# An expert layer's V side: from gathered rows to a dense product for two of three token blocks

## The chip, the cores and the metric

The kernel runs on one core of one Trainium2 chip, all in float32. The metric is device time in microseconds (us) of one execution.

## The reference, cut to what matters

One layer of a streaming encoder for 384 tokens of 2048 numbers. Two kinds of attention and two layer norms are the same before and after the change. What the change touches is the last part, an expert layer: for each token 8 heads score 128 + 128 keys, choose 16 of 128 x 128 = 16384 experts, and

```python
def peer_block(xb, w_q, subkeys, u_tab, v_tab):
    ...
    u = u_tab[eidx]                                   # (tokens, 8, 16, 2048)
    act = jax.nn.gelu(jnp.einsum('nd,nhkd->nhk', xb, u), approximate=False) * g
    return jnp.einsum('nhk,nhkd->nd', act, v_tab[eidx])
```

so that each token reads 128 rows of 8 KB from the table U and 128 rows from the table V (each 16384 x 2048, 134 MB). The result is added to alpha times the token's row and layer-normed.

## The kernel before

**Blocks.** The 384 tokens are three blocks of 128, one token on each partition. Block 0 goes first through the output projection, the first layer norm (LN1), the queries and the choice of experts; blocks 1 and 2 follow together as a second group, whose output projection (`project_out`, line 931) and queries (`project_query`, line 958) run while block 0's experts are under way.

**The expert layer.** A group g is one head of one block; there are 24, in the order of the blocks. For each of its 16 picks k, GpSimd issues two indirect DMAs, `gather_u` (line 454) and `gather_v` (line 462). Each brings one row of 8 KB to each of 128 partitions, 1 MB together. U rows have 4 buffers (`u_row`), V rows 4 (`v_row`). VectorE multiplies a U row with the token's row and sums it (`dot`, line 1383). After 16 dots ScalarE takes the gelu (line 700) and VectorE multiplies it with the gate (`weigh`, line 1396). ScalarE writes each coefficient column onto a diagonal (`spread`, line 709), and TensorE multiplies that diagonal matrix with the V row in four matmuls of 512 columns, which add up in PSUM (`add_rows`, line 1036). The sum of a block starts from alpha times its rows (`start_block`, line 1028).

**The choice.** `choose` on VectorE finds the top 16 of a pair of heads (lines 1282 to 1374): four calls for block 0, four for blocks 1 and 2 together. All but the first are interleaved with the dots of a group, two dots at each point where the choice waits for itself.

**Order.** Everything is in the order of the code on each engine. GpSimd's queue takes gathers of V for group g and of U for group g + 1 in turn, and each waits for its buffer: U for the dot four rows back, V for the matmuls four rows back. SyncE's queue brings weights (`w_out`, `w_q`, 1 MB each, two buffers for the second group) as TensorE frees them, and stores the result. `ln2` (lines 1417 to 1433) ends each block.

Of the kernel before, what the change touches and what calls it, by code (L numbers as in the profile page):

```python
# [31 lines left out]
P = 128  # L32
D = 2048
DT = D // P
NB = 3
# [19 lines left out]
U_SLOTS = V_SLOTS = 4  # L55
DIAGS = V_SLOTS
# [9 lines left out]
def build(nc, x_t, x_rows, w_heads, kd_cache, ks_cache, vd_cache, vs_cache, w_out, lam_vecs, subln,  # L66
          ln1, ln2, w_q, subkeys, peer_u, peer_v, y_out, kd_out, ks_out, v_out):
    ctx = ExitStack()
    with ctx:
# [74 lines left out]
        diag = cut(DIAGS * P).rearrange("p (s n) -> p s n", s=DIAGS)  # L144
        spare = [cut(ROW), cut(ROW)]
        normed = cut(D)
        u_row = w_slot[0:U_SLOTS]
        v_row = [arena[:, 3, :], arena[:, 0, :]] + spare

        wq_slot = w_slot[4:6] + spare  # L150
        w_pair = w_slot[4:6]

        ident = sb("ident", [P, P])
        ident_alpha = sb("ident_alpha", [P, P])
        mean_mat = sb("mean_mat", [P, P])
        zeros = sb("zeros", [P, 256])
        dist = sb("dist", [P, 2, 256])
        stick_mask = sb("stick_mask", [P, 5 * P])
# [38 lines left out]
        dots = sb("dots", [P, K])  # L197
        gelu = sb("gelu", [P, K])
        coef = sb("coef", [P, HEADS, K])
# [33 lines left out]
        def sems(name):  # L233
# [4 lines left out]
        pair_loaded = [sem(f"pair_loaded{i}") for i in range(2)]  # L238
# [13 lines left out]
        u_dotted, gelu_ready, coef_ready, diag_ready, v_added = (  # L252
            sem("u_dotted"), sem("gelu_ready"), sem("coef_ready"), sem("diag_ready"), sem("v_added"))
# [10 lines left out]
        POOL_CONSTS = 35  # L264

        def x1_chunk(b, n):
            return x1[:, b, :].rearrange("p (n c) -> p n c", n=4)[:, n, :]

# [10 lines left out]
        def _(sp):  # L279
# [75 lines left out]
            for i in range(2):  # L355

                sp.wait_ge(query_done[0], 3 * 4 + i + 1)
                sp.dma_start(w_pair[i], w_out[i]).then_inc(pair_loaded[i], 16)
            with sp.Fori(1, 8) as n:
                for i in range(2):  # L360
                    sp.wait_ge(wo_used[1], (n - 1) * 2 + i + 1)
                    sp.dma_start(w_pair[i], w_out[n * 2 + i]).then_inc(pair_loaded[i], 16)
            for i in range(2):
                sp.wait_ge(wo_used[1], 14 + i + 1)
                sp.dma_start(w_pair[i], w_q[i]).then_inc(pair_loaded[i], 16)

            sp.wait_ge(ln1_done[1], 4 * 2)
            sp.dma_start(ln_rows[:, :, :], ln2).then_inc(ln_loaded, 16)
            with sp.Fori(1, 8) as n:
                for i in range(2):  # L370
                    sp.wait_ge(query_done[1], (n - 1) * 2 + i + 1)
                    sp.dma_start(w_pair[i], w_q[n * 2 + i]).then_inc(pair_loaded[i], 16)
            for b in range(NB):
                for half in range(2):
                    cols = slice(half * D // 2, (half + 1) * D // 2)
                    sp.wait_ge(y_ready, 4 * b + 2 * half + 2)
                    sp.dma_start(y_out[b][:, cols], normed[:, cols]).then_inc(y_stored, 16)
# [4 lines left out]
        def _(pool):  # L382
# [21 lines left out]
            const(pool.memset(ident_alpha[:, :], 0.0))  # L404
            hide(ident_alpha[:, :], ALPHA, [[-1, P]], 0, 1, ALU.not_equal)
# [42 lines left out]
            def take_idx(dst, g):  # L448
                pool.tensor_copy(dst, expert[:, g, :]).then_inc(idx_copied, 1)

            def gather_u(g, k, par):

                wait_apart(pool, "pool", u_dotted, g * K + k + 1)
                pool.indirect_dma_start(  # L454
                    out=u_row[k % U_SLOTS], out_offset=None, in_=peer_u,
                    in_offset=bass.IndirectOffsetOnAxis(ap=idx_u[:, par, k:k + 1], axis=0),
                ).then_inc(u_loaded[k % U_SLOTS], 16)

            def gather_v(g, k, par):

                wait_apart(pool, "pool", v_added, g * K + k + 1)
                pool.indirect_dma_start(  # L462
                    out=v_row[k % V_SLOTS], out_offset=None, in_=peer_v,
                    in_offset=bass.IndirectOffsetOnAxis(ap=idx_v[:, par, k:k + 1], axis=0),
                ).then_inc(v_loaded[k % V_SLOTS], 16)

            def step(g, par, last=False):

                if not last:

                    if not (isinstance(g, int) and g == 0):
                        wait_apart(pool, "pool", u_dotted, g * K + U_SLOTS)
                    take_idx(idx_u[:, 1 - par, :], g + 1)
                if not (isinstance(g, int) and g < 2):
                    wait_apart(pool, "pool", v_added, (g - 1) * K + V_SLOTS)
                take_idx(idx_v[:, par, :], g)
                wait_apart(pool, "pool", idx_copied, g * 2 + (2 if last else 3))
                for k in range(K):
                    gather_v(g, k, par)
                    if not last:  # L480
                        gather_u(g + 1, k, 1 - par)


            pool.wait_ge(gates_ready[0], 1)
            pool.wait_ge(wo_used[0], 4 * 4)
            take_idx(idx_u[:, 0, :], 0)
            pool.wait_ge(idx_copied, 1)
            for k in range(K):
                gather_u(0, k, 0)

# [1036 lines left out]
```

## Time and profile before

| | us |
|---|---|
| median of 3 runs | 2740.8 |
| lowest and highest run | 2735.05, 2741.23 |
| span of the profiled execution (its first to its last instruction) | 2737.7 |
| of it TensorE busy | 2306.9 |
| VectorE busy | 1334.3 |
| GpSimd busy | 909.5 |
| ScalarE busy | 455.4 |
| DMA over the span | 961.17 MB, 351 GB/s |

The profile is of one execution and gives no time of its own beside the span, which lies 3.1 us under the median and within the runs. Engine times are sums of busy time over stages with different limits. The granted clock of TensorE is given as a share of its upper level: 1.00 is 2.4 GHz, 0.50 is 1.2 GHz.

### The profile page before, as it was taken

The page shows a single profiled execution, that of the slowest core. Times are in us where ns is not written, and L with a number is a line of the kernel's source. Part 1 is how long each engine was busy: PE and PEld are TensorE (multiplying, and loading weights), DVE is VectorE, ACT ScalarE, POOL GpSimd, SP SyncE. Part 2 cuts the span into 40 slices and gives each one's busy share as a digit, 9 for nine tenths or more (in the row PEclk, how much of TensorE's full clock was granted, in tenths as well). Part 3 has the DMA queues.
Part 4 walks back from the last instruction along what each step waited for, and adds up shares of the span by engine and source line. Part 5 has one row for each costly group of instructions (what it writes and reads, how often), then busy time and mean ns, then how long its engine had stood idle before and what let it go on. Part 6 is the DMA issues. An engine that isn't in the chain of part 4 may idle for free.

```text
span 2737.7 us, 24751 instructions
## 1 busy us (share of the span) xinstructions
PE 2306.9 (84%) x8236; PEld 1340.1 (49%) x8236; DVE 1334.3 (49%) x1910; ACT 455.4 (17%) x901; POOL 909.5 (33%) x879
## 2 busy tenths in 40 slices
PE   8999999899889887999997777777777777777778
PEld 8999999749334333655553222322232332223323
DVE  3333343255745545466578644444445444444441
ACT  3333344321011011001111100000001011111101
POOL 2000000001544354444444444434343544444441
PEclk9999999999999999999999999999999999999998
DMA  6433343468999999999998999999999999999996
GB/s 248 157 138 134 136 154 128 196 230 315 404 422 389 392 422 422 421 422 388 422 394 340 409 422 422 422 422 422 422 422 422 413 422 422 421 422 422 422 422 220
DMA packets 134185, 961.17 MB, mean 351 GB/s; under 512 B 15232, under 2 KB 15360, under 8 KB 22016
## 3 DMA queue, kind: packets, MB, share of 16 engines
q0 software_dynamic: 112256, 811.65, 71.8%
q1 hardware_dynamic: 21888, 149.04, 14.4%
q8 instruction: 18, 0.29, 0.0%
q14 instruction: 23, 0.19, 0.0%
HBM read 951.19 MB, written 9.44 MB: 351 GB/s over the span
## 4 chain that ended last, share of the span: by engine, by line
DMA 42%; PE 42%; issue 7%; DVE 5%; POOL 2%; ACT 1%; POOLq 0%; DVEq 0%; ACTq 0%; SPq 0%
DMA scratch<-peer_v,idx_v 31%; PE bank L1036 17%; DMA arena<-peer_u,idx_u 11%; PE bank L931 4%; PE bank L809 3%; PE bank L810 3%; PE bank L813 3%; PE bank L958 3%; PE bank L831 2%; PE bank L827 2%; PE bank L828 2%; PE bank L898 1%; DVE arena L1383 1%; POOL arena L454 1%; POOL arena L462 1%
## 5 line engine op out<-in xcount | busy, mean ns | idle before, releaser
L1383 DVE CUSTOM_DVE_ANT_0 arena<-arena,x 128x2048 f32<-128x2048 f32 x384 | 879.1, 2292 | 917.9 <-DMA arena<-peer_u,idx_u 912.2
L1036 PE MATMUL bank<-arena,scratch 128*128 128x512 f32 x1536 | 719.3, 617 | 190.1 <-DMA arena<-peer_v,idx_v 126.3
L1036 PE MATMUL bank<-scratch 128*128 128x512 f32 x1536 | 699.5, 601 | 166.4 <-DMA scratch<-peer_v,idx_v 163.6
L1036 PEld LDWEIGHTS bank<-arena,scratch 128*128 128x128 f32 x1536 | 291.7, 196 | 605.7 <-issue 447.1
L1036 PEld LDWEIGHTS bank<-scratch 128*128 128x128 f32 x1536 | 282.3, 190 | 577.3 <-issue 412.4
L454 POOL DMA_INDIRECT arena<-peer_u,idx_u x384 | 434.0, 1130 | 197.9 <-issue 119.6
L462 POOL DMA_INDIRECT arena<-peer_v,idx_v x192 | 219.2, 1142 | 609.9 <-PE bank L1036 492.3
L709 ACT ACTIVATE scratch<-ident,coef 128x128 f32<-128x128 f32 x384 | 146.3, 399 | 1261.9 <-PE bank L1036 1230.1
L462 POOL DMA_INDIRECT scratch<-peer_v,idx_v x192 | 210.2, 1095 | 373.0 <-PE bank L1036 354.0
L1105 DVE TENSOR_TENSOR arena_rounded<-arena,w_high 128x1024 fp32r<-128x1024 f32 x96 | 114.1, 1226 | 266.4 <-ACT w_high L533 266.4
L931 PE MATMUL bank<-arena 128*128 128x512 f32 x384 | 180.5, 625 | 25.7 <-DVE x L1218 22.2
L809 PE MATMUL bank<-x_high,w_high 128*128 128x384 f32 x512 | 178.6, 349 | 13.4 <-DVE arena_rounded L1099 11.7
L810 PE MATMUL bank<-arena_rounded,w_high 128*128 128x384 f32 x512 | 172.1, 336 | 0.0
L813 PE MATMUL bank<-x_high,arena_rounded 128*128 128x384 f32 x512 | 172.1, 336 | 0.0
L958 PE MATMUL bank<-arena 128*128 128x256 f32 (+1 forms) x768 | 144.4, 348 | 2.5 <-ACT arena L653 2.3
L958 PEld LDWEIGHTS bank<-arena 128*128 128x128 f32 x768 | 127.1, 193 | 19.9 <-issue 7.5
L931 PEld LDWEIGHTS bank<-arena 128*128 128x128 f32 x384 | 75.9, 201 | 121.3 <-issue 116.0
L533 ACT ACTIVATE w_high<-arena 128x1024 fp32r<-128x1024 f32 x96 | 98.3, 1053 | 131.3 <-PE bank L810 125.3
L827 PE MATMUL bank<-w_high,x_high 128*128 128x256 f32 x384 | 110.3, 287 | 0.0
L831 PE MATMUL bank<-arena_rounded,x_high 128*128 128x256 f32 x384 | 108.6, 283 | 0.0
L828 PE MATMUL bank<-w_high,arena_rounded 128*128 128x256 f32 x384 | 108.6, 283 | 0.0
L809 PEld LDWEIGHTS bank<-x_high,w_high 128*128 128x128 f32 x512 | 97.2, 190 | 16.4 <-issue 11.7
(176 smaller groups left out, 1491.3 us busy)
## 6 DMA issues: line engine op xcount, KB each, us to landing
arena<-w_heads SPq DMA_DIRECT2D x32, 1024.0 KB, 5.0
arena<-w_out SPq DMA_DIRECT2D x32, 1024.0 KB, 4.9
arena<-w_q SPq DMA_DIRECT2D x24, 1024.0 KB, 6.8
arena<-w_heads SPq DMA_DIRECT2D x8, 2048.0 KB, 8.8
scratch<-w_q SPq DMA_DIRECT2D x8, 1024.0 KB, 6.9
arena<-peer_u,idx_u POOLq DMA_INDIRECT x384
cache<-kd_cache SPq DMA_DIRECT2D x8, 512.0 KB, 3.4
cache<-ks_cache SPq DMA_DIRECT2D x8, 512.0 KB, 4.4
```

Source lines behind the costliest of these rows:

```text
L454: pool.indirect_dma_start(out=u_row[k % U_SLOTS], out_offset=None, in_=peer_u, in_offset=bass.IndirectOffsetOnAxis(ap=idx_u[:, par, k:k + ...
L462: pool.indirect_dma_start(out=v_row[k % V_SLOTS], out_offset=None, in_=peer_v, in_offset=bass.IndirectOffsetOnAxis(ap=idx_v[:, par, k:k + ...
L809: pe.matmul(out, high, x_high[:, t, :], start=(t == 0), stop=False)
L810: mm = pe.matmul(out, high, x_low[:, t, :], start=False, stop=False)
L813: mm = pe.matmul(out, low, x_high[:, t, :], start=False, stop=(t == DT - 1))
L827: pe.matmul(out, x_high[:, t, tokens], high, start=(t == 0), stop=False)
L828: mm = pe.matmul(out, x_low[:, t, tokens], high, start=False, stop=False)
L831: mm = pe.matmul(out, x_high[:, t, tokens], w_v_low[:, t, :], start=False, stop=(t == DT - 1))
L931: mm = pe.matmul(out[:, :], mixedT[grp][:, ((g + 2) % 4) * 4 + e, i * P:(i + 1) * P], slot[:, e * 512:(e + 1) * 512], start=(g == 0 and e ...
L958: mm = pe.matmul(bank[4 + i][:, c * n:(c + 1) * n], slot[:, t * P:(t + 1) * P], x1T[grp][:, t, :], start=(t == 0), stop=(t == DT - 1))
L1036: mm = pe.matmul(bank[4 * half + j][:, :], diag[:, k % DIAGS, :], v_row[k % V_SLOTS][:, j * 512:(j + 1) * 512], start=False, stop=True, sk ...
L1383: dve.tensor_tensor_reduce(u_row[slot], u_row[slot], x1[:, b, :], 1.0, 0.0, ALU.mult, ALU.add, dots[:, k:k + 1]).then_inc(u_dotted, 1)
```

## The change

**V side of blocks 0 and 1.** Their V rows are no longer gathered. For each of the two blocks the kernel builds a matrix of 16384 coefficients for each of 128 tokens and multiplies it with the whole table V, which SyncE's queue brings in 128 tiles of 128 rows (1 MB each, four buffers). The matrix comes about token by token: VectorE writes two one-hot matrices for a token (its 128 picks against the 128 values of the second key, and against those of the first key times the coefficient), TensorE multiplies them to 128 x 128 coefficients in PSUM, and ScalarE copies four tokens at a time into a buffer ordered by expert. Block 0's matrix (8 MB) is then stored to memory and read back in 32 chunks; block 1's stays on chip. The tokens of block 0 are placed between the dots of groups 11 to 14, those of block 1 after the first dots of block 2, 12 at each dot. The product over the 128 tiles comes after both: for each tile four matmuls of 512 columns for each block.

**Block 2** still gathers its V rows, now with two buffers, 20 to 22 rows behind the U rows. VectorE adds them: row times coefficient plus the sum (`add_row`).

**Around it.** The second group's weights have four buffers. The gathers of U run alone through blocks 0 and 1. The second layer norm of all three blocks comes at the very end, from SBUF. Loops are written out.

```diff
-U_SLOTS = V_SLOTS = 4
+U_SLOTS = 4
+V_SLOTS = 2
+RING = 4
+DENSE = 2
+GROUPS_DENSE = DENSE * 8
+A_CHUNK = 4
+HOT_SLOTS = 6
+LOW_KEYS = 96
+ADD_BEHIND = K + 4
+V_BEHIND = ADD_BEHIND + V_SLOTS
...
+            sp.wait_ge(ln1_done[1], 4 * 2)
+            load_tile(0)
+            load_tile(1)
+            sp.wait_ge(half_read[1], 4 + LEAD)
+            load_tile(2)
+            load_tile(3)
+            sp.wait_ge(a_copied, 2 * P // 4)
+            sp.dma_start(a_kept[:, 0:LOW_KEYS, :], by_expert[0]).then_inc(a_spilled, 16)
+            sp.dma_start(a_kept[:, LOW_KEYS:TILES, :], by_expert[1]).then_inc(a_spilled, 16)
+            sp.wait_ge(gates_ready[1], 4)
+            sp.wait_ge(a_spilled, 32)
+            for c in range(2):
+                load_a(c)
+            for t in range(RING, TILES):
+                sp.wait_ge(tile_used, t - RING + 1)
+                load_tile(t)
+                if t % A_CHUNK == 0 and t // A_CHUNK + 1 < TILES // A_CHUNK:
+                    load_a(t // A_CHUNK + 1)
...
+            for i in range(HEADS * K):
+                g, k = i // K, i % K
+                if k == 0:
+                    pool.wait_ge(idx_copied, copies)
+                gather_u(i)
+                if k == K // 2 and g + 1 < HEADS:
+                    take_u(g + 1)
...
+                j = i - GROUPS_DENSE * K - V_BEHIND
+                if j >= V_SLOTS:
...
+                    gather_v(j)
...
+            def spread(b, i):
+                act.wait_ge(hot_used, b * P + 4 * i + 4)
+                src = bank[1 + i % 2][:, :].rearrange("p (n k) -> p n k", n=4)
+                for piece, (lo, hi) in zip(by_expert, ((0, LOW_KEYS), (LOW_KEYS, TILES))):
+                    act.activation(piece[:, :, 4 * i:4 * i + 4].rearrange("p k n -> p n k"), src[:, :, lo:hi],
+                                   ACT.Copy).then_inc(a_copied, 1)
...
-            def add_rows(g, quarter, half):
-                for k in range(4 * quarter, 4 * quarter + 4):
-                    pe.wait_ge(diag_ready, g * K + k + 1)
-                    pe.wait_ge(v_loaded[k % V_SLOTS], (g * (K // V_SLOTS) + k // V_SLOTS) * 16 + 16)
-                    for j in range(4):
-                        mm = pe.matmul(bank[4 * half + j][:, :], diag[:, k % DIAGS, :],
-                                       v_row[k % V_SLOTS][:, j * 512:(j + 1) * 512], start=False, stop=True,
-                                       skip_group_check=True)
-                    mm.then_inc(v_added, 1)
...
+            def place_token(b, n):
+                at = b * P + n
+                i = at // 4
+                if n % 4 == 0 and i >= 2:
+                    pe.wait_ge(a_copied, 2 * (i - 1))
+                pe.wait_ge(hot_ready, 2 * at + 2)
+                slot = at % HOT_SLOTS
+                pe.matmul(bank[1 + n // 4 % 2][:, n % 4 * P:(n % 4 + 1) * P], hot[:, slot, 0, :], hot[:, slot, 1, :],
+                          start=True, stop=True).then_inc(hot_used, 1)
...
+            pe.wait_ge(a_copied, 2 * DENSE * P // 4)
+            for t in range(TILES):
+                pe.wait_ge(tile_loaded[t % RING], (t // RING) * 16 + 16)
...
+                for b, coefs in enumerate((a_slot[:, c % A_SLOTS, t % A_CHUNK, :], own)):
+                    for j in range(4):
+                        mm = pe.matmul(bank[4 * b + j][:, :], coefs, v_tile[t % RING][:, j * 512:(j + 1) * 512],
+                                       start=(t == 0), stop=(t == TILES - 1), skip_group_check=True)
+                mm.then_inc(tile_used, 1)
...
+            def hot_token(b, n):
+                at = b * P + n
+                if n == 0:
+                    dve.wait_ge(picks_copied, b + 1)
+                if at >= HOT_SLOTS:
+                    dve.wait_ge(hot_used, at - HOT_SLOTS + 1)
+                slot = at % HOT_SLOTS
+                dve.tensor_scalar(hot[:, slot, 0, :], iota_row[:, :], by_pick[:, 1, n:n + 1], None, ALU.is_equal)\
+                   .then_inc(hot_ready, 1)
+                dve.tensor_scalar(hot[:, slot, 1, :], iota_row[:, :], by_pick[:, 0, n:n + 1], by_pick[:, 2, n:n + 1],
+                                  ALU.is_equal, ALU.mult).then_inc(hot_ready, 1)
+            def add_row(i):
...
+                dve.wait_ge(v_loaded[i % V_SLOTS], (i // V_SLOTS) * 16 + 16)
+                dve.scalar_tensor_tensor(out=residual2, in0=v_row[i % V_SLOTS], scalar=coef[:, g, k:k + 1],
+                                         in1=residual2, op0=ALU.mult, op1=ALU.add).then_inc(v_added, 1)
...
+            for j in range(4):
+                dots_and_choice(6 + j, 1, j)
+            dots_of(10)
+            for g in range(11, 15):
+                for k in range(K):
+                    dot(g // H, g, k)
+                    for n in range(2):
+                        hot_token(0, ((g - 11) * K + k) * 2 + n)
+            dots_of(15)
+            done = 0
+            for i in range(H * K):
+                g, k = GROUPS_DENSE + i // K, i % K
+                dot(g // H, g, k)
+                if i > 4:
+                    for n in range(done, min(done + 12, P)):
+                        hot_token(1, n)
+                    done = min(done + 12, P)
+                if i >= ADD_BEHIND:
+                    add_row(i - ADD_BEHIND)
+            weigh(HEADS - 1)
+            for i in range(H * K - ADD_BEHIND, H * K):
+                add_row(i)
+            for b in range(DENSE):
+                add_dense(b)
+            for b in range(NB):
+                ln2(b)
```

## Rows read from the trace of the kernel before

**Rows 1.** Windows: us, TensorE, loads, VectorE, ScalarE, GpSimd busy, clock, DMA share, GB/s.

```profile
651.00:726.60 75.60, 62.70 (x319) 42.23 (x319) 53.84 (x104) 5.31 (x13) 33.12 (x27) 0.94 0.98 402
1178.90:1273.00 94.10, 89.67 (x294) 53.93 (x294) 62.47 (x142) 11.53 (x24) 39.86 (x35) 1.00 1.01 422
1600.00:2000.00 400.00, 299.39 (x646) 117.01 (x644) 186.28 (x166) 31.56 (x85) 162.12 (x171) 0.99 1.01 422
2667.00:2725.00 58.00, 56.89 (x128) 24.83 (x128) 0.29 (x2) 7.42 (x18) 11.86 (x13) 0.97 0.73 257
```

**Rows 2.** Page, part 3: the software queue (packets, MB, share of 16 engines).

```profile
q0 software_dynamic: 112256, 811.65, 71.8%
```

**Rows 3.** Waits from 1700 to 2000: us in total, times, longest.

```profile
DVE arena L1383 <- DMA arena<-peer_u,idx_u: 160.6, 61, 2.7
```

**Rows 4.** Timeline of VectorE: dots back to back, and dots in the steady stretch.

```profile
1190.22 2.29 DVE L1383 CUSTOM_DVE_ANT_0 arena<-arena,x 128x2048 f32<-128x2048 f32 x1
...
1192.43 2.29 DVE L1383 CUSTOM_DVE_ANT_0 arena<-arena,x 128x2048 f32<-128x2048 f32 x1
...
1700.37 2.29 DVE L1383 CUSTOM_DVE_ANT_0 arena<-arena,x 128x2048 f32<-128x2048 f32 x1 [2.68 <-DMA arena<-peer_u,idx_u]
...
1705.35 2.29 DVE L1383 CUSTOM_DVE_ANT_0 arena<-arena,x 128x2048 f32<-128x2048 f32 x1 [2.68 <-DMA arena<-peer_u,idx_u]
```

**Rows 5.** Line 1383 by itself: ns min/median/max, first and last start us.

```profile
L1383 DVE CUSTOM_DVE_ANT_0 arena<-arena,x x384: 2228/2293/2375, 659.2 to 2664.5; 128x2048 f32<-128x2048 f32 x192
```

**Rows 6.** VectorE's busy time in line 1383 alone, in two stretches of one group each.

```profile
659.10:726.70 67.60, 36.89 (x32) 0.93 1.01 414
1179.00:1274.00 95.00, 36.59 (x32) 1.00 1.01 422
```

**Rows 7.** Instructions by line and shape: busy us, mean ns, idle before.

```profile
L1175 DVE SCALAR_TENSOR_TENSOR scratch<-scratch,lam_inv 128x256 f32<-128x256 f32 x16 | 7.7, 479 | 0.0
...
L1204 DVE SCALAR_TENSOR_TENSOR arena<-arena,gain 128x512 f32<-128x512 f32 x6 | 4.5, 752 | 0.2
...
L1168 DVE TENSOR_SCALAR scratch<-scratch,row_inv 128x128 f32<-128x128 f32 x8 | 2.2, 280 | 0.0
```

**Rows 8.** Timeline of VectorE: three scalar operations in a row (256, 128, 256 columns).

```profile
347.15 0.81 DVE L1168 TENSOR_SCALAR scratch<-scratch,row_inv 128x256 f32<-128x256 f32 x3
```

**Rows 9.** Timeline of TensorE; each f32 matmul leaves two records.

```profile
646.35 1.44 PE L970 MATMUL bank<-cache 128*128 x8
...
748.74 7.03 PE L931 MATMUL bank<-arena 128*128 128x512 f32 x16
755.61 7.03 PE L1036 MATMUL bank<-arena,scratch 128*128 128x512 f32 x16
...
2667.95 8.83 PE L1036 MATMUL bank<-arena,scratch 128*128 128x512 f32 x16 [2.16 <-ACT scratch L709]
```

**Rows 10.** DMA queues from 670 to 678, both loaded: packets, MB, share.

```profile
q1 hardware_dynamic: 236, 1.73, 51.9%
q0 software_dynamic: 233, 1.65, 49.4%
```

**Rows 11.** DMA issues by line: count, KB each, median us to landing.

```profile
arena<-w_out SPq DMA_DIRECT2D x32, 1024.0 KB, 4.9
```

**Rows 12.** Timeline of GpSimd: issue of a gather alone, and two beside back-to-back dots.

```profile
662.29 0.94 POOL L454 DMA_INDIRECT arena<-peer_u,idx_u  x1 [5.25 <-DVE dots L1383]
...
1193.33 2.21 POOL L454 DMA_INDIRECT arena<-peer_u,idx_u  x1 [3.43 <-DVE dots L1383]
...
1197.08 2.11 POOL L454 DMA_INDIRECT arena<-peer_u,idx_u  x1 [0.30 <-issue]
```

**Rows 13.** Timeline of the end: block 2's ln2 on VectorE, and SyncE's stores.

```profile
2724.88 2.49 DVE L1417 BATCH_NORM_STATS2 stats<-bank 128x6 f32<-128x512 f32 x4 [57.50 <-PE bank L1036]
...
2732.08 2.99 SPq L377 DMA_DIRECT2D y_out<-scratch  x2
...
2734.01 0.69 DVE L1432 TENSOR_TENSOR scratch<-scratch,ln_rows 128x512 f32<-128x512 f32 x1
```

More of the change, by code:

```diff
@@ L352, in _ @@
                     sp.dma_start(wq_slot[i], w_q[j * 4 + i]).then_inc(wq_loaded[i], 16)
[L355 to L365, printed above, removed]
@@ L368, in _ @@
+            sp.wait_ge(tile_used, TILES - 2)
             sp.dma_start(ln_rows[:, :, :], ln2).then_inc(ln_loaded, 16)
[L369 to L372, printed above, removed]
             for b in range(NB):
@@ L467, in step @@
[L467 to L481, printed above, removed]
@@ L499, in _ @@
[L499 to L511 removed]
+                    out=v_row[i % V_SLOTS], out_offset=None, in_=peer_v,
@@ L514, in _ @@
+            for j in range((HEADS - GROUPS_DENSE) * K - V_BEHIND, (HEADS - GROUPS_DENSE) * K):
+                if j % K == 0:
+                    take_v(GROUPS_DENSE + j // K)
+                    copies += 1
+                    pool.wait_ge(idx_copied, copies)
+                gather_v(j)
         @block.scalar
@@ new lines, in queries @@
+            def queries(j):
+                for i in range(2):
+                    copy_query(1, j, i)
+                for i in range(2):
+                    copy_keys(1, j, i)
+            queries(0)
+            activate(5)
+            for j in range(3):
+                queries(j + 1)
+                gate_numerators(1, j)
+                activate(6 + j)
+            gate_numerators(1, 3)
+            activate(9)
+            activate(10)
+            act.wait_ge(gates_ready[1], 4)
+            copy_picks(0)
@@ L782, in _ @@
+            for g in range(11, 15):
+                for i in range(8):
+                    spread(0, (g - 11) * 8 + i)
+                activate(g)
+            activate(15)
+            copy_picks(1)
+            act.wait_ge(a_spilled, 32)
+            for i in range(P // 4):
+                spread(1, i)
+            for g in range(16, HEADS):
+                activate(g)
+            for b in range(NB):
+                ln2_scale(b)
         @block.tensor
@@ L1052, in _ @@
             pe.wait_ge(diff_normed, 6)
[L1053 to L1061 removed]
+            for i in range(16):
+                n, g = i // 4, i % 4
+                pe.wait_ge(ring_loaded[i % RING], (i // RING) * 16 + 16)
+                if g == 0 and n >= 2:
+                    pe.wait_ge(residual_ready[1], (n - 1) * 2)
+                project_out(1, g, wq_slot[i % RING], out_banks(n))
             for i in range(2):
@@ new lines, in turn_picks @@
+            def turn_picks(b):
+                groups = slice(b * H, (b + 1) * H)
+                pe.wait_ge(coef_ready, (b + 1) * H)
+                if b:
+                    pe.wait_ge(picks_copied, b)
+                else:
+                    pe.wait_ge(residual_ready[1], 8)
+                for s, picks in enumerate((picked_keys[:, 0, groups, :], picked_keys[:, 1, groups, :],
+                                           coef[:, groups, :])):
+                    mm = pe.transpose(bank[0][:, s * P:(s + 1) * P], picks.rearrange("p g k -> p (g k)"), ident[:, :])
+                mm.then_inc(picks_turned, 1)
@@ L1413, in ln2, with add_dense @@
+            def add_dense(b):
+                dve.wait_ge(tile_used, TILES)
+                for j in range(4):
+                    dve.scalar_tensor_tensor(out=x1_chunk(b, j), in0=x1_chunk(b, j), scalar=ALPHA,
+                                             in1=bank[4 * b + j][:, :], op0=ALU.mult, op1=ALU.add)\
+                       .then_inc(dense_added, 1)
             def ln2(b):
-                half = b % 2
-                dve.wait_ge(v_added, (b + 1) * H * K + V_SLOTS)
+                rows = last_rows[b]
```

358 lines of the change are left out of this document (167 added, 191 removed).

## The prediction

> **What bounds the kernel now.** The view by stretches comes first. From 1600 to 2000, a stretch of the long steady part, the DMA engines are busy all the time and move 422 GB/s, while TensorE works 299 of 400 us, VectorE 186 and GpSimd 162 [rows 1]. The software queue alone carries 811.65 MB [rows 2], nearly all of it the 768 gathers of 1 MB. The timeline shows the pace: 4.98 us from dot to dot, in which one row of U and one of V arrive [rows 4], so 2.49 us for each MB. 1.0486 MB at 422 GB/s is 2.485 us; I call that a unit. VectorE's waits say the same: 160.6 us in 300 for U rows, never more than 2.7 at a time [rows 3]. The transfers set the time from the first dot at 659.2 to the last at 2664.5 [rows 5]; the last 16 V rows are then TensorE's (56.89 of 58 us [rows 1]), and ln2 with its store ends it [rows 13].
>
> **The change: traffic.** 256 gathers of V go; 128 tiles come, and block 0's matrix is 8 units out and 8 in. That is 112 units less, 278 us, and the most that there is to win if the queue stayed full. It doesn't: in blocks 0 and 1 only U is left, with four buffers, so VectorE has to keep pace there. I therefore add up four stages.
>
> **Stage 1, first dot to the end of block 1's dots.** A dot that waits for nothing takes 2.21 us [rows 4], less than a unit. The choice is what is left of VectorE's busy time when the dots are taken out: 53.84 - 36.89 = 17 us for block 0 (its residual included) and 62.47 - 36.59 = 26 for the later ones [rows 1, 6].
> - Group 0 lasted 67.5 us [rows 6] before any V row was due, and keeps that.
> - Groups 1 and 2: VectorE 37 + 17 = 54 us; 16 U rows and some 8 weights are 24 units, 60. Two of 60: 120.
> - Groups 3, 4 and 5 have little but dots: 16 units are 40 us. Residual 2, the part of LN1 that the four filled buffers don't hide 8, four weights 10: together 140.
> - Groups 6 to 9, one later choice each: 36.6 + 26 + 2 for small waits and the two new copies of picks, 64.5; four make 258. The transfers, 20 units or 50 us, are hidden.
> - Group 10: 40.
> - Groups 11 to 14, two tokens after each dot, four one-hot operations. Such an operation takes 0.28 us by itself [rows 7], and three in a row with more columns take 0.81 [rows 8]; I take 0.25. 64 times 2.21 + 1.0 is 205.
> - Group 15: 16 units of U and 8 of the matrix going out, 60.
>
> The sum is 890. Lower bound: VectorE's work alone, 566 for dots, 155 for choices, 64 for tokens, about 12 for LN1: some 800. Upper bound: 950, if every bare group goes at 2.53 us a row (below) and the weights are not overlapped. Stage 1 ends at 659 + 890 = 1549.
>
> **Stage 2, block 1's tokens.** 16 dots 35 us, 256 one-hot operations 64, the last copy some 3: 102. TensorE's part is hidden: four matmuls of this size take 1.44 us [rows 9], 0.36 a token against 0.5 on VectorE. So is ScalarE's, two copies for four tokens; it is busy 32 of 400 us [rows 1] and loses 256 diagonals. Bounds: 86 with operations at 0.2, and 190 if each token goes through VectorE and TensorE in turn (1.2 us: 0.5 for the one-hots, 0.72 for a matmul at half the clock). The product, which waits for the last copy, starts at 1651. Nothing but the product stands behind that wait.
>
> **Stage 3, the product beside block 2's gathers.** For one tile TensorE has eight matmuls, 16 records. 16 follow the previous 16 by 6.87 us [rows 9], so 128 tiles take 879 us. A tile with its share of the matrix needs 1.114 MB in that time, 162 GB/s. Left to move are 108 U rows, 126 V rows, 124 tiles and 7.5 units of matrix, 365.5 units: 908 us. The transfers decide, and TensorE's 879 is hidden by 29 us.
>
> The adds: 479 ns at 256 columns and 752 at 512 [rows 7], 1.07 ns a column, so 2.39 us at 2048. A dot and an add are 4.6 us, and a pair of rows gets what the tiles leave, 260 GB/s or 8.1 us. So VectorE is hidden; without the tiles a pair would come every 4.98 us, and it would still just keep up. GpSimd's queue now has an add ahead of each gather of U; VectorE does both in the same order, so that wait costs nothing while the pair takes 8 us. Last, 20 V rows remain when the dots are over. Two buffers then turn round in add 2.39, signal 0.8 (dot over at 661.5, gather at 662.29 [rows 5, 12]), issue 0.94 [rows 12] and landing 4.9, as a weight of the same size [rows 11]: 9.0 us for two rows, 4.5 instead of 2.49 each. That costs 40 more; it costs nothing if tiles are still filling the queue, and 75 if the issue is held up as well. The last add ends at 1651 + 908 + 40 = 2599.
>
> **Stage 4, the end.** The norms of blocks 0 and 1 had lain under block 2's transfers; now three stand in a row. One takes 9.8 us from 2724.88 to 2734.70, and the last store 3 more to the end of the span at 2737.7 [rows 13]. Eight residual chunks at 0.75 at most [rows 7] are 6, three norms 29.5, the store 3: 38.5, against 13 before.
>
> **The sum** is 2637.5 against a span of 2737.7. The median of the runs lies 3 us above that span, so 2640.
>
> **Two rules weighed.** The queues: with both loaded, SyncE's got 51.9% and the software queue 49.4% [rows 10]. At half of 422 a tile would arrive in 5.3 us, before TensorE needs it at 6.87. The Trainium skill (DMA: Bandwidth & Descriptors, Queues, rings and completion order) has each DMA engine take turns between the queues that have work, packet by packet; by that the tiles are never late and the sum stands.
> GpSimd: a gather's issue takes 0.94 us alone, but 2.21 and 2.11 when dots follow each other [rows 12]. The first begins at 1193.33 and is over 0.8 us after the dot that ends at 1194.72 [rows 4, 12]. Held by one dot, a U buffer's turn is dot 2.21, issue 3.0, landing 4.9: 10.1 for four rows, 2.53 each, hardly more than a unit. The Trainium skill (GPSIMD Engine Reference, Key points) says that GpSimd shares its SBUF interfaces with VectorE and contends with instructions that read two SBUF operands. Dots and adds are such, and the change makes VectorE run without gaps; by that rule each issue may be held longer than by one dot, the second rival below.
>
> **Rivals.**
> 1. *The tiles come late* (slower). If SyncE's queue got a quarter, 105 GB/s, the gathers would be over in 774 us with 77 tiles done, and the other 51 would take TensorE 350: 1124 in place of 948, and 2816 in the end. From under some 30% on, the kernel is slower than before. For it: the four tiles ask only as one is freed. Against: [rows 10]. Chance 0.08.
> 2. *Gathers held at issue* (no change). Held by two instructions, a turn is 12.6 us, 3.15 a row. The eight groups with dots alone or with weights lose 0.66 x 128 = 85, the last V rows 22: 2747. For it: [rows 12]. Against: there a boundary between two dots was enough. Chance 0.08.
> 3. *Tokens in lockstep.* Block 1's tokens need one-hots, matmul and release in turn; at 1.2 us a token instead of 0.5 they cost 90 more: 2730. Six slots speak against it; that TensorE has idled before, and starts at the lower clock, for it. Chance 0.10.
> 4. *The product at the lower clock.* 16 records took 8.83 us instead of 7.03 after a pause [rows 9]. At 1.2 GHz throughout a tile takes 13.7, the product 1758: 3450. With 75% work or more the granted clock was 0.94 to 1.00 [rows 1]. Chance 0.03.
> 5. *Better than forecast.* Stage 1 at its lower bound and the last V rows under the tiles: 2640 - 90 - 40 = 2510. The first six groups share the queue with weights, which speaks against it. Chance 0.07.
>
> **How the numbers follow.** The forecast has 0.64 and the time 2640. From 2560, halfway to rival 5, to 2730, the third rival's time, about 8 in 10 are held; stage 1 alone moves the sum by -90 to +60. A difference under 0.3%, 8 us, can't be told from none here. Faster: the forecast, the fifth and most of the third, 0.80. Same: most of the second and a little of the third, 0.07. Slower: the first, the fourth and what the first two stages may hide, 0.13.
>
> **What would show it.** In the profile after: dots of groups 6 to 9 without waits for U rows, and of groups 3, 5 and 10 about 2.5 us apart; block 2's dots from about 1549; the product from about 1651, 6.9 us a tile with the clock near 1.00; the DMA at 422 GB/s from there until the tiles end; then V rows 4 to 5 us apart, and 38 us from the last add to the end. It is wrong if TensorE waits for tiles, if dots in stage 1 wait for rows whose gather was issued late, or if VectorE waits for TensorE between one-hots.

## The result

The changed kernel takes 2715.6 us (median of 4 runs, 2712.2 to 2719.4) against 2741.0 of before (4 runs): a ratio of 0.9912, 95% interval 0.990 to 0.9924. It is faster, but by a quarter of the forecast: 0.9%, where 2640 would have been 3.7%. The time lies inside the range of 2560 to 2730, near its upper end. The profiled execution has a span of 2710.6 us against the 2637.5 of the sum; the 73 us between them are what has to be explained.

The view by stretches, cut where the forecast cut its stages; a group lasts from its first dot to the first dot of the next. The first six rows are stage 1 (groups 0 to 2, 3 to 5, 6 to 9, 10, 11 to 14, 15), then stage 2, three rows of stage 3 up to the last dot, its last V rows, and stage 4. Columns as in [rows 1].

```profile
659.30:861.40 202.10, 133.46 (x421) 68.17 (x420) 154.35 (x281) 10.33 (x18) 71.18 (x51) 0.85 0.94 380
861.40:1030.60 169.20, 79.19 (x351) 67.45 (x352) 133.57 (x189) 20.14 (x31) 81.92 (x51) 0.69 0.89 349
1030.60:1288.60 258.00, 58.61 (x262) 51.01 (x260) 240.24 (x533) 16.41 (x25) 126.57 (x68) 0.61 0.76 292
1288.60:1335.70 47.10, 0.00 (x0) 0.00 (x0) 36.72 (x35) 0.53 (x2) 29.25 (x16) 0.50 0.84 317
1335.70:1537.50 201.80, 77.50 (x253) 59.82 (x254) 200.33 (x388) 33.13 (x66) 162.52 (x69) 0.50 0.95 332
1537.50:1601.50 64.00, 0.96 (x4) 0.66 (x3) 36.85 (x36) 1.28 (x4) 36.20 (x19) 0.50 1.00 398
1601.50:1704.70 103.20, 59.45 (x259) 52.83 (x259) 95.96 (x290) 34.42 (x66) 26.15 (x20) 0.67 0.57 208
1704.70:1800.00 95.30, 95.30 (x222) 42.29 (x223) 52.88 (x40) 0.00 (x0) 46.85 (x25) 1.00 0.93 383
1800.00:2500.00 700.00, 700.00 (x1632) 309.89 (x1631) 393.23 (x265) 1.30 (x6) 314.97 (x184) 1.00 1.01 420
2500.00:2586.20 86.20, 83.90 (x196) 36.86 (x194) 51.57 (x36) 0.01 (x1) 39.08 (x20) 1.00 0.96 394
2586.20:2673.50 87.30, 0.00 (x0) 0.00 (x0) 49.31 (x23) 1.49 (x2) 20.90 (x21) 0.51 0.67 240
2673.50:2710.60 37.10, 0.00 (x0) 0.00 (x0) 29.51 (x54) 9.67 (x15) 0.00 (x0) 0.50 0.21 85
```

Against the forecast, in us:

| stretch | forecast | measured | difference |
|---|---|---|---|
| groups 0 to 2 | 187.5 | 202.1 | +15 |
| groups 3 to 5 | 140 | 169.2 | +29 |
| groups 6 to 9 | 258 | 258.0 | 0 |
| group 10 | 40 | 47.1 | +7 |
| groups 11 to 14 | 205 | 201.8 | -3 |
| group 15 | 60 | 64.0 | +4 |
| stage 2, tokens of block 1 | 102 | 103.2 | +1 |
| stage 3 up to the last dot (345.5 units) | 858 | 881.5 | +23 |
| the last 20 V rows (20 units and 40) | 90 | 87.3 | -3 |
| stage 4 | 38.5 | 37.1 | -1 |

Two things are to be seen. Where VectorE works nearly all the time (240 of 258, 200 of 202, 96 of 103 us) the sum held to a few us. That groups 6 to 9 met it exactly is luck: VectorE's work there is 240 us and not the 250 taken, its pauses 18 and not 8. Where it waits for U rows (groups 0 to 5, 10 and 15) the sum was short by 55, although over these stretches the DMA moved only 317 to 398 GB/s, not the 422 of [rows 1].

Two views answer to [rows 5] and [rows 2]: line 1383 is now line 1450, and the software queue has a third less to carry.

```profile
L1450 DVE CUSTOM_DVE_ANT_0 arena<-arena,x x384: 2228/2284/2365, 659.3 to 2583.9; 128x2048 f32<-128x2048 f32 x192
```

```profile
q0 software_dynamic: 75392, 543.20, 51.1%
q1 hardware_dynamic: 45216, 300.04, 28.2%
```

Inside group 10, where there is nothing but dots, VectorE's timeline shows clusters of four, with a gap after each:

```profile
1304.92 2.29 DVE L1450 CUSTOM_DVE_ANT_0 arena<-arena,x 128x2048 f32<-128x2048 f32 x1 [0.37 <-DMA arena<-peer_u,idx_u]
...
1307.38 2.29 DVE L1450 CUSTOM_DVE_ANT_0 arena<-arena,x 128x2048 f32<-128x2048 f32 x1 [0.16 <-DMA arena<-peer_u,idx_u]
...
1312.35 2.29 DVE L1450 CUSTOM_DVE_ANT_0 arena<-arena,x 128x2048 f32<-128x2048 f32 x1 [0.20 <-DMA arena<-peer_u,idx_u]
...
1317.37 2.29 DVE L1450 CUSTOM_DVE_ANT_0 arena<-arena,x 128x2048 f32<-128x2048 f32 x1 [2.72 <-DMA arena<-peer_u,idx_u]
```

and GpSimd's timeline of the same stretch shows issues that last up to 3 us, where [rows 12] had 0.94 and 2.2:

```profile
1307.49 3.00 POOL L524 DMA_INDIRECT arena<-peer_u,idx_u  x1 [1.71 <-DVE dots L1450]
1310.79 2.17 POOL L524 DMA_INDIRECT arena<-peer_u,idx_u  x1 [0.30 <-issue]
1313.26 2.20 POOL L524 DMA_INDIRECT arena<-peer_u,idx_u  x1 [0.30 <-issue]
1315.76 0.94 POOL L524 DMA_INDIRECT arena<-peer_u,idx_u  x1 [0.30 <-issue]
1319.94 2.98 POOL L524 DMA_INDIRECT arena<-peer_u,idx_u  x1 [3.25 <-DVE dots L1450]
```

From 1304.92 to 1317.37 a U buffer's turn is 12.45 us for four rows, 3.1 a row and not 2.53. The first issue of a cluster, from 1307.49 to 1310.49, ends 0.8 us after the dot that ends at 1309.67; the next two end 0.8 us after a dot as well. The first issue's row, the fourth after that of the dot at 1304.92, is taken up at 1317.37, 6.9 us after the issue ended. Between the clusters the DMA falls to 188 GB/s (1311.5 to 1312.5).

### The profile page after: what moved, and what is told of

Its sections match the earlier page's. It is cut to its first block and busy times, and to the rows that moved or that the text cites. A ratio compares the mean times of both kernels' runs of the same rounds, so it can differ in the third digit from the quotient of the medians.

```text
span 2710.6 us, 21134 instructions
## 1 busy us (share of the span) xinstructions
PE 1914.9 (71%) x7706; PEld 1271.9 (47%) x7706; DVE 1734.1 (64%) x2574; ACT 358.8 (13%) x632; POOL 989.2 (36%) x606
## 5 line engine op out<-in xcount | busy, mean ns | idle before, releaser
L524 POOL DMA_INDIRECT arena<-peer_u,idx_u x384 | 630.6, 1642 | 554.8 <-DVE dots L1450 473.9
L1500 DVE SCALAR_TENSOR_TENSOR scratch<-scratch,gate 128x2048 f32<-128x2048 f32 x128 | 301.0, 2351 | 413.7 <-DMA scratch<-peer_v,idx_v 413.6
L533 POOL DMA_INDIRECT scratch<-peer_v,idx_v x128 | 312.2, 2439 | 501.4 <-DVE scratch L1500 493.4
L1122 PE MATMUL bank<-masks 128*128 128x128 f32 x512 | 137.0, 433 | 307.3 <-DVE masks L1487 307.2
L1122 PEld LDWEIGHTS bank<-masks 128*128 128x128 f32 x512 | 112.8, 297 | 331.7 <-DVE masks L1487 233.3
L1139 PE MATMUL bank<-ln_rows,scratch 128*128 128x512 f32 x512 | 230.3, 592 | 1.2 <-ACT arena L775 1.2
L1139 PE MATMUL bank<-cache,arena 128*128 128x512 f32 x512 | 230.2, 592 | 0.0
L1139 PE MATMUL bank<-ln_rows,arena 128*128 128x512 f32 x512 | 230.2, 592 | 0.0
L1139 PE MATMUL bank<-cache,scratch 128*128 128x512 f32 x512 | 230.2, 592 | 0.0
L1139 PEld LDWEIGHTS bank<-cache,scratch 128*128 128x128 f32 x512 | 97.3, 190 | 122.5 <-issue 122.5
```

The source lines that it names most:

```text
L524: pool.indirect_dma_start(out=u_row[k % U_SLOTS], out_offset=None, in_=peer_u, in_offset=bass.IndirectOffsetOnAxis(ap=idx_u[:, g % 2, k:k ...
L533: pool.indirect_dma_start(out=v_row[i % V_SLOTS], out_offset=None, in_=peer_v, in_offset=bass.IndirectOffsetOnAxis(ap=idx_v[:, g % 2, k:k ...
L1122: pe.matmul(bank[1 + n // 4 % 2][:, n % 4 * P:(n % 4 + 1) * P], hot[:, slot, 0, :], hot[:, slot, 1, :], start=True, stop=True).then_inc(ho ...
L1139: mm = pe.matmul(bank[4 * b + j][:, :], coefs, v_tile[t % RING][:, j * 512:(j + 1) * 512], start=(t == 0), stop=(t == TILES - 1), skip_gro ...
L1500: dve.scalar_tensor_tensor(out=residual2, in0=v_row[i % V_SLOTS], scalar=coef[:, g, k:k + 1], in1=residual2, op0=ALU.mult, op1=ALU.add).th ...
```

## The experiments

All ratios are against the kernel before. Theory H says that a gather's issue is held while VectorE runs instructions with two operands in SBUF, and that with four buffers the queue then runs low. The rival R says that the weights of blocks 1 and 2, whose ring the change widened from two buffers to four, take the queue from the U rows. A third, L, says that a software gather simply lands late.

**1. Two buffers for the weights again.** One part of the change is undone; the tiles keep their ring of four.

```diff
+W_RING = 2
...
-sp.dma_start(wq_slot[i % RING], w_out[i]).then_inc(ring_loaded[i % RING], 16)
+sp.dma_start(wq_slot[i % W_RING], w_out[i]).then_inc(ring_loaded[i % W_RING], 16)
...
-sp.dma_start(wq_slot[i % RING], w_q[i]).then_inc(ring_loaded[i % RING], 16)
+sp.dma_start(wq_slot[i % W_RING], w_q[i]).then_inc(ring_loaded[i % W_RING], 16)
```

> One part of the change undone: the weights of blocks 1 and 2 go through two buffers again and not four; the product's tiles keep their four. Theory A (the ring of four took the queue from the U rows): group 0 falls from 84.8 us to 73 to 77, group 5 from 71.7 to 58 to 64, groups 1 to 3 and 6 to 8 give some of it back as with the weights that wait for a group, total 2700 to 2708. Rival C, all is given back: 2712 to 2720. Rival D, two buffers starve TensorE and a choice waits for its keys: groups 6 to 9 grow beyond 265 us in sum, total above 2720.

Measured: 2699.1 us, ratio 0.9837 (0.981 to 0.9863), some 16 us below the changed kernel. Group 0 takes 74.0 us and not 84.8, group 5 67.6 and not 71.7; group 1 gives back 4.4 (66.2, from 61.8). Stage 1 is 924 us long, 18 less. SyncE's queue by itself explains group 0: the changed kernel moves this from 660 to 744

```profile
q0 software_dynamic: 2672, 19.40, 55.4%
q1 hardware_dynamic: 2118, 15.39, 43.9%
```

and with two buffers this from 660 to 733:

```profile
q0 software_dynamic: 2675, 19.42, 63.9%
q1 hardware_dynamic: 1528, 11.11, 36.8%
```

The U rows are the same 19.4 MB. 4.28 MB of weights less at 2.485 us for 1.0486 MB are 10.1 us, and the group is 10.8 shorter. R is right for group 0. Group 5 fell less than expected, since 8.37 MB of weights still come beside its rows (8.39 in the changed kernel), and groups 3, 4 and 10 moved little (44.0, 50.9 and 47.6, from 46.7, 50.8 and 47.1).

**2. Weights that wait for the group ahead of their use**, with the ring of four.

```diff
+if i >= 4:
+    sp.wait_ge(u_dotted, i // 4 * K - 4 + U_SLOTS)
 sp.dma_start(wq_slot[i % RING], w_out[i]).then_inc(ring_loaded[i % RING], 16)
...
+if i >= 4:
+    sp.wait_ge(u_dotted, (5 + i // 4) * K - 4 + U_SLOTS)
 sp.dma_start(wq_slot[i % RING], w_q[i]).then_inc(ring_loaded[i % RING], 16)
```

> Each four weights of blocks 1 and 2 now wait on SyncE until four rows before the group of dots ahead of their use (w_out 4 to 15 for groups 1, 2 and 3, w_q 4 to 15 for groups 6, 7 and 8). Theory A, the ring of four lets SyncE's queue run ahead and take the queue's time from the U rows of groups 0 and 5: group 0 falls from 84.8 us to 60 to 68, group 5 from 71.7 to about 50, groups 6 to 9 keep their sum of 258 because VectorE bounds them, and stage 1 falls from 942 to some 905; total 2675 to 2690. Theory B, these groups are long because a software gather with four buffers is slow there whatever SyncE does: groups 0 and 5 stay within 5 us and the total stays at 2715. Theory C, the bytes only move: groups 0 and 5 fall, groups 1 to 3 and 6 to 8 grow by as much, total 2710 to 2720.

Measured: 2705.3 us, 0.987 (0.9853 to 0.9886), between A and C. Group 0 falls by 7 to 78.0, group 5 by 11 to 60.4, but group 3 grows from 46.7 to 52.4 and group 7 from 65.2 to 70.8. Stage 1 is 932 us long, 10 less: a good half of what is won is given back where the weights land instead. The profiled execution, the slowest of its four, is only 2 us shorter than the changed kernel's, the fastest of its four. So the weights are a real part of the miss, not the larger one.

**3. Dots with one operand in PSUM.** ScalarE copies block 1's x to four PSUM banks that are idle from the last choice to the product; the dots of groups 10 to 15 read it there.

```diff
+for j in range(4):
+    act.activation(wide_bank[:, j * 512:(j + 1) * 512], x1_chunk(1, j), ACT.Copy).then_inc(x_copied, 1)
...
-dve.tensor_tensor_reduce(u_row[slot], u_row[slot], x1[:, b, :], 1.0, 0.0, ...)
+x_row = wide_bank[:, :] if 10 <= g < GROUPS_DENSE else x1[:, b, :]
+dve.tensor_tensor_reduce(u_row[slot], u_row[slot], x_row, 1.0, 0.0, ...)
```

> Groups 10 to 15 read block 1's x from four PSUM banks, to which ScalarE copied it, so that a dot there has one operand in SBUF and not two; nothing else is changed. Theory H, GpSimd's issue of a gather is held while VectorE runs instructions with two SBUF operands: the issues in group 10 fall from 2.2 to 3.0 us to about 1, the period of four rows from 12.5 to 10.5 us, group 10 from 47.1 to 40 to 42 us, group 15 from 63.9 to about 60; groups 11 to 14 stay near 50, VectorE's own work; total 8 to 10 us lower, about 2706. Theory L, the long issue is the gather's own and the landing sets the turn: issues stay at 2.2 to 3.0, group 10 at 46 to 48, total 2715.

Measured: 2700.3 us, 0.9853 (0.9836 to 0.9869). That is 15 us below the changed kernel, where H had expected 8 to 10; the profiled executions differ by 10. Group 10 takes 39.4 us, the forecast's 40; group 15 59.0. The other bare groups, which still read SBUF, did not fall (group 3 48.8, group 4 51.3). GpSimd's timeline in group 10:

```profile
1306.73 0.94 POOL L527 DMA_INDIRECT arena<-peer_u,idx_u  x1 [1.86 <-DVE dots L1459]
1309.22 0.94 POOL L527 DMA_INDIRECT arena<-peer_u,idx_u  x1 [1.55 <-DVE dots L1459]
1311.70 0.94 POOL L527 DMA_INDIRECT arena<-peer_u,idx_u  x1 [1.54 <-DVE dots L1459]
```

VectorE's, of the same stretch:

```profile
1311.63 2.29 DVE L1459 CUSTOM_DVE_ANT_0 arena<-arena,wide_bank 128x2048 f32<-128x2048 f32 x1 [0.20 <-DMA arena<-peer_u,idx_u]
...
1314.11 2.29 DVE L1459 CUSTOM_DVE_ANT_0 arena<-arena,wide_bank 128x2048 f32<-128x2048 f32 x1 [0.19 <-DMA arena<-peer_u,idx_u]
...
1316.59 2.29 DVE L1459 CUSTOM_DVE_ANT_0 arena<-arena,wide_bank 128x2048 f32<-128x2048 f32 x1 [0.18 <-DMA arena<-peer_u,idx_u]
```

The dot itself is as long as before, 2.29 us; only the second operand's place differs. Now no issue waits for it, and a row comes every 2.48 us, which is a unit. For these groups this is H, and L is out: the same gathers into the same buffers keep the pace as soon as they are issued in time. The Trainium skill (GPSIMD Engine Reference, Key points) says that GpSimd contends on its SBUF interfaces with VectorE instructions that have two SBUF inputs; the rows agree, 2.2 to 3.0 us against 0.94.

**4. Six buffers for U** in groups 1 to 15, on top of experiment 1. The two more are V's, for which no V row comes in these groups; in the changed kernel they are half of the weights' ring of four.

```diff
+u_row = u_row + spare
...
+    wide = K <= i < GROUPS_DENSE * K
+    slot = (4, 5, 0, 1, 2, 3)[(i - K) % 6] if wide else i % U_SLOTS
...
```

> The weights of blocks 1 and 2 in two buffers, and U with six buffers in groups 1 to 15 (the two of V, which are idle there); block 2 has four and two as before. To be read beside the run with two weight buffers alone. Theory L, a bare row waits for the turn of its buffer (some 12.5 us for four rows): with six the rows come every 2.5 us, groups 3, 4 and 10 fall from 46.7, 50.8 and 47.1 us to 40, 45 and 40, group 15 from 63.9 to about 60, total 18 to 25 us below the run with two weight buffers. Theory H, GpSimd issues one gather after the other and each is held to a boundary between two dots, 2.2 to 3.0 us and 0.3 more: more buffers don't help what is serial, rows stay at 2.8 to 3.0 us, groups 3, 4 and 10 within 2 us of what they are, total within 6 us of the run with two weight buffers.

Measured: 2647.7 us, 0.9659 (0.9643 to 0.9675), 51 below experiment 1, twice what the better theory expected. Group 10 takes 39.0 us. The issues are still held, and the rows keep the queue's pace all the same:

```profile
1265.94 2.18 POOL L536 DMA_INDIRECT arena<-peer_u,idx_u  x1 [0.30 <-issue]
1268.43 2.17 POOL L536 DMA_INDIRECT arena<-peer_u,idx_u  x1 [0.30 <-issue]
1270.90 2.19 POOL L536 DMA_INDIRECT scratch<-peer_u,idx_u  x1 [0.30 <-issue]
```

One issue behind the other, 2.18 and 0.30 make 2.48, a unit as well: with two more rows in flight the queue no longer runs low between the clusters (426 GB/s from 1265 to 1275). The expectation that serial issues would keep the rows at 2.8 to 3.0 us was wrong. The stretches of groups 0 to 2, 3 to 5, 6 to 9, 10 and 15:

```profile
658.80:844.80 186.00, 138.11 (x429) 69.21 (x427) 153.47 (x282) 10.32 (x18) 85.34 (x53) 0.89 0.99 407
844.80:993.90 149.10, 70.99 (x322) 59.65 (x323) 132.07 (x189) 20.20 (x31) 95.58 (x51) 0.72 0.97 389
993.90:1238.50 244.60, 66.56 (x291) 57.39 (x289) 239.00 (x532) 16.47 (x25) 129.71 (x68) 0.64 0.84 325
1238.50:1277.60 39.10, 0.00 (x0) 0.00 (x0) 36.24 (x35) 0.31 (x2) 32.39 (x16) 0.50 0.87 340
1477.60:1534.10 56.50, 0.95 (x4) 0.66 (x3) 36.62 (x35) 1.29 (x4) 30.52 (x15) 0.50 0.99 405
```

Against experiment 1 every one of them fell: by 10, 13, 9, 9 and 7 us. VectorE's busy time did not; its waits did. Groups 6 to 9, which the forecast had bounded by VectorE, had still held waits of 9 us. Stage 1 is 875 us, 15 below the forecast.

**5. Block 0's matrix read back only for 16 tiles.** The product uses these coefficients over again for the other 112 tiles, so the result for block 0 is not the layer's.

```diff
-if t % A_CHUNK == 0 and t // A_CHUNK + 1 < TILES // A_CHUNK:
+if t % A_CHUNK == 0 and t // A_CHUNK + 1 < A_SLOTS:
     load_a(t // A_CHUNK + 1)
```

> Left out: of block 0's matrix only the first 16 of 128 tiles' coefficients are read back, and the product uses them over and over for the rest; 28 transfers of 256 KB, 7.3 MB, go. Theory B, bytes set the pace from the product's start to the last dot (420 GB/s throughout): 7.0 units of 2.485 us, the last dot comes 15 to 18 us earlier while the product keeps its 880 us, total 2695 to 2700. Theory P, the product sets the pace (TensorE busy all the time, its end within 3 us of the last dot): nothing moves, total 2712 to 2718.

Measured: 2695.2 us, 0.9823 (0.9787 to 0.986). The product starts at 1712.6 and its last matmuls still end 881 us later, but the last dot ends at 2557.6, 845 us after the product's start and not 881.5:

```profile
1712.60:2557.60 845.00, 845.00 (x1965) 374.08 (x1966) 497.61 (x338) 1.30 (x6) 399.88 (x227) 1.00 1.01 417
2557.60:2593.40 35.80, 35.80 (x84) 15.58 (x82) 15.83 (x10) 1.50 (x2) 6.73 (x8) 1.00 0.87 338
```

TensorE is busy throughout in both, so its full digits say nothing of who sets the pace of the dots; the bytes do. The dots gain 36 and not 17.5 us: when they end, five tiles (35.8 at 6.87 us) are still to come, whose 5 units, 12 us, moved behind them. Most of the other 6 us lies at the product's opening: group 17 takes 104.4 us and not 113.4, 9 less, where groups 18 to 22 lose 5 each on average. In the changed kernel an issue is held there for 7.21 us (shown below), here for 2.75:

```profile
1713.08 2.75 POOL L524 DMA_INDIRECT arena<-peer_u,idx_u  x1 [4.83 <-DVE dots L1450]
```

Of the 36 us, 20 reach the end of the span: the product starts 8 us later than in the changed kernel, and the last V rows, beside the tiles that are still to come, take 96 us and not 87.

**6. The last V rows in U's buffers too.** The last 22 V rows go into the four buffers of U and the two of V, in the order in which they come free.

```diff
+free = [("u", 0, "dot", 124), ("v", 0, "add", 104), ("u", 1, "dot", 125), ("v", 1, "add", 105),
+        ("u", 2, "dot", 126), (None, None, "add", 106), ("u", 3, "dot", 127)]
...
-out=v_row[i % V_SLOTS], ...
+out=(u_row if kind == "u" else v_row)[slot], ...
```

> The last 22 V rows are gathered into the four buffers of U too, each as the last dots free it; no other change. Theory T, the last 20 rows take 4.27 us each because two buffers turn round with the queue half idle: with six buffers they come every 2.5 to 2.7 us, the stretch from the end of the last dot to the end of the last add falls from 87 to 50 to 55 us, total 2680 to 2685. Rival R, a row's transfer by itself is slow there (for instance because one gather alone does not fill the DMA engines): the rows stay above 4 us apart, total 2710 to 2716. Rival S, the adds are held up by VectorE: 20 adds at 2.35 us bound it at 47, no less than that.

Measured: 2675.8 us, 0.976 (0.9741 to 0.9779), 40 us below the changed kernel. From the last dot to the last add it is 52.6 us and not 87.3, with the queue at 388 GB/s and not 240, and VectorE nearly full:

```profile
2585.70:2638.30 52.60, 1.77 (x5) 0.46 (x3) 49.42 (x22) 1.48 (x2) 36.31 (x18) 0.55 0.93 388
```

So the turn of two buffers set those rows' pace, as the forecast had it. In the changed kernel the add of a row begins 4.9 us after its issue ended (issued from 2662.78 for 0.94, added at 2668.64), the landing taken from [rows 11]; L is out here too. Here, with two rows under way at most, the issues but one take 0.94 us.

**7. Norms between the last adds.** The residuals and norms of blocks 0 and 1 are put behind the last adds piece by piece.

```diff
+steps = [step for b in range(DENSE) for step in [partial(add_dense, b)] + ln2(b)]
 for i in range(H * K - ADD_BEHIND, H * K):
     add_row(i)
+    if steps:
+        steps.pop(0)()
...
```

> The residuals and norms of blocks 0 and 1 are put between the last 20 adds, a piece behind each add, as the order on VectorE alone; nothing else is changed. Theory T (VectorE waits some 38 us in the last 85 for V rows): the 26 us of these two norms and the residuals vanish in those waits, from the last add to the end it is 13 us and not 37, total 2688 to 2695. Rival: the pieces delay the adds, and with two buffers each delay moves the next gather as well, so that half of it is given back: total 2700 to 2708.

Measured: 2689.6 us, 0.9829 (0.9801 to 0.9856). From the last add to the end there are 13.0 us and not 37.1:

```profile
2675.30:2688.30 13.00, 0.00 (x0) 0.00 (x0) 8.38 (x16) 3.22 (x5) 0.00 (x0) 0.50 0.20 81
```

The pieces fit into the waits for V rows, though not wholly: the last 21 adds take 91.7 us from the start of the first to the end of the last, where the changed kernel needs 87.5, so 4 of the 24 us are given back. That the last add comes almost where it did (2675.4, from 2673.5) has a share of luck: no issue is held for 7 us at this execution's product opening, and its last dot ends at 2579.2 and not 2586.2. What the forecast added for stage 4 was worked out rightly, and not necessary.

**8. All remedies together**: experiments 1 to 4, 6 and 7.

> A version with every remedy: weights that wait for the group ahead of their use and two buffers for them, six U buffers in groups 1 to 15, block 1's x in PSUM for the dots of groups 10 to 15, the last 22 V rows into U's buffers, and the residuals and norms of blocks 0 and 1 between the last adds. Summed from the single runs: weights 10 us, PSUM 10, six buffers 0 to 15; at the end VectorE's own work bounds, 20 adds 47, residuals 5, two norms 17, against 87 and 24 before, so some 42 less and not 57. Total 2635 to 2655. If the remedies overlap (six buffers and PSUM both aim at groups 10 and 15), the upper end.

Measured: 2584.3 us (2581.6 to 2589.2), 0.9433 (0.9415 to 0.9451): 5.7% faster than before and 4.8% faster than the changed kernel, 51 us below the lower end of what was expected. The miss is the six buffers, which I had put at 0 to 15 and which bring 49 in stage 1 (experiment 4 against 1). Stage 1 is 80 us shorter than in the changed kernel; experiment 4, which has the ring of two as well, was 67 shorter and experiment 3 13, so these two add up, and the weights that wait bring nothing on top. Its stages 1 to 3, the last adds, and the end:

```profile
658.50:1521.20 862.70, 360.03 (x1296) 249.18 (x1295) 795.64 (x1454) 84.69 (x148) 406.79 (x274) 0.66 0.95 370
1521.20:1625.50 104.30, 59.09 (x260) 52.85 (x260) 95.88 (x290) 34.48 (x67) 21.30 (x18) 0.67 0.56 205
1625.50:2499.70 874.20, 874.20 (x2037) 387.13 (x2038) 497.90 (x339) 1.36 (x7) 401.86 (x230) 1.00 1.01 417
2499.70:2570.10 70.40, 4.99 (x12) 1.90 (x10) 68.47 (x60) 7.89 (x12) 24.88 (x18) 0.56 0.84 325
2570.10:2583.10 13.00, 0.00 (x0) 0.00 (x0) 8.36 (x16) 3.23 (x5) 0.00 (x0) 0.50 0.20 81
```

VectorE now works 796 of 863 us in stage 1, where the prediction had put its work alone at some 800, and 68 of 70 behind the last dot. What is left lies in stage 3, where bytes and TensorE end together, and in stage 2, where the queue moves 205 GB/s.

## Why the prediction was wrong

- **The step that failed: the price of a bare U row in stage 1** (bare: with little but dots on VectorE), and in it the landing of 4.9 us. "Groups 3, 4 and 5 have little but dots: 16 units are 40 us" and "Group 10: 40" took a row at a unit. The prediction had weighed the held issue, "dot 2.21, issue 3.0, landing 4.9: 10.1 for four rows", and called that hardly more than a unit. Measured in group 10 is a turn of 12.45: 2.57 from the dot's start to the issue, 3.00 of issue as taken, and 6.88 until the row is taken up. The 4.9 came from weights, and it holds for a row that is alone: group 10's first gather, issued while nothing else is under way, is taken up 4.7 us after its issue ended:

```profile
1291.16 2.75 POOL L524 DMA_INDIRECT arena<-peer_u,idx_u  x1 [6.01 <-DVE dots L1450]
```

```profile
1298.61 2.34 DVE L1450 CUSTOM_DVE_ANT_0 arena<-arena,x 128x2048 f32<-128x2048 f32 x1 [1.00 <-DMA arena<-peer_u,idx_u]
```

  With other rows under way it is longer, 6.4 us even in experiment 3. There the issue takes 0.94, the turn 9.9, and the full queue sets the pace; so the held issue and the longer landing together made the row 3.1 us.
- **The second rival had the held issue, but its turn of 12.6 us is near 12.45 by luck.** It had the issue held by two instructions, 2.5 us more in a turn of 10.1, with the landing still at 4.9; in group 10 no issue lasts longer than 3.02. I set it aside because in [rows 12] a single boundary between dots had been enough, and in group 10 it still is. What grew is how often an issue is held, since VectorE has fewer pauses: 43 of 384 issues of U lasted over 2 us before, 137 after. Its price was too high: 85 us for eight groups and 22 for the last V rows. Those eight (they must be 0 to 5, 10 and 15) took 55 more than the sum, and not for this reason alone, and the V rows at the end are issued in 0.94, all but one. So the time fell between forecast and rival, at 2716.
- **Group 0 and the weights in stage 1.** "Lasted 67.5 us" misread [rows 6], whose window ends at 726.7. Before the change group 1's first dot starts only at 732.68:

```profile
732.68 2.29 DVE L1383 CUSTOM_DVE_ANT_0 arena<-arena,x 128x2048 f32<-128x2048 f32 x1
```

  So group 0 took 73.5 us there, and 74.0 with the ring of two (experiment 1). Of the 17 us that were missing, 6 are this reading and 11 the ring of four, with which SyncE runs ahead: 15.39 MB beside group 0's rows. "Four weights 10" for groups 3 to 5 is a miscount, whatever the ring: 8.39 MB, 8 units, come beside group 5's rows. With six buffers groups 3 to 5 take 149 us, the forecast's 140 and the four weights that it left out. Over all of stage 1, experiment 1 puts the ring at 18 us, and experiment 4 two buffers more for U at 49, of which the forecast lacked 34.
- **Stage 2 held**: 103 us for 102. In VectorE's timeline the 16 one-hots between two dots take 3.62 us (1699.00 to 1702.62), 0.23 each for the 0.25 taken, and the dots waited 8 us in all for their rows. TensorE's matmuls came in bursts of 24 records (5.68 us, then 2 us idle): no lockstep, the third rival was wrong.
- **Stage 3 was decided by bytes**, as predicted (experiment 5), and 8.07 us from dot to dot, from 1904.83 to 1912.90, answer to the 8.1 worked out. Of the 23 us too many, more than half lie at its ends: 383 GB/s up to 1800 and 394 from 2500 on cost some 8 and 5 against 420, 420 in place of 422 costs 3, and 365 MB went where 362 were counted, 6. The opening is the held issue again: four rows lay ready, four dots ran on end, and one issue lasted 7.21 us, in which the DMA moved 2 GB/s; the next dot waited 8.05:

```profile
1705.18 7.21 POOL L524 DMA_INDIRECT arena<-peer_u,idx_u  x1 [4.83 <-DVE dots L1450]
1712.69 0.94 POOL L524 DMA_INDIRECT arena<-peer_u,idx_u  x1 [0.30 <-issue]
```

```profile
1719.70 2.29 DVE L1450 CUSTOM_DVE_ANT_0 arena<-arena,x 128x2048 f32<-128x2048 f32 x1 [8.05 <-DMA arena<-peer_u,idx_u]
```

- **The tiles were never late**, so the first rival was wrong: a tile took 9.1 to 9.7 us to land and not 5.3, but four were under way, and the product's 2048 records waited 1.2 us in all. SyncE's queue had 39.3% from 1800 to 2500. The fourth rival was wrong as well: the clock was 1.00, 2.4 GHz, from the product's first 95 us on, though it had been 0.67 on average through the tokens, between the level of 1.2 GHz and that.
- **The last V rows and the end held**: 4.37 us a row for 4.5, 37.1 us for 38.5. A slip in the range changes nothing: halfway to rival 5 is 2575, not 2560.

What stays open: why one boundary between dots lets an issue through in group 10, while at the product's opening an issue was held over two, until the dots were over (7.2 us in six of the nine traces with the change, 2.75 in experiments 5, 7 and 8); how rows under way together lengthen a landing from 4.7 to 6.4 us and more; and how much of groups 3 to 5 the held issues alone cost, since their x was not put into PSUM.

## What to carry to other kernels

A change that takes bytes from a full queue makes another engine the neighbour of the bound, and its habits then count: here VectorE ran dot on dot and thereby held GpSimd's issues more often than before. Take a landing from rows that have as much company as yours will have. Price a gather by its buffer's whole turn (use, signal, held issue, landing) over the number of buffers, and give buffers that the change has freed to the transfers that remain: two of them brought more than the change itself. And look at what else in the diff has grown: a ring deepened for one purpose ran ahead of another, and held the two buffers that the rows were short of.

## What the runs showed that I had not expected

- A gather's issue took 0.94 us beside dots that read one operand from PSUM, 2.2 to 3.0 beside dots with both in SBUF, and 7.21 at the product's opening, beside four such dots on end. The copy of the indices on GpSimd stretched likewise, from 0.20 us to as much as 2.23 in the changed kernel.
- A dot with an operand in PSUM is no longer than with both in SBUF: 2.29 us for 2048 columns, 2.21 from start to start (group 10 of the last version took 35.4 us, sixteen of them).
- With six buffers, rows whose issues are held came at the pace of the full queue in group 10: 2.18 us of issue and 0.30 between two make 2.48.
